# A delta-rule inverse on 32x32 diagonal quarters instead of 64x64 halves

**Profiler page.** The page is one execution under the profiler, slowest core; times in us unless marked ns, Lnnn a source line. Parts: engine busy times, 40 slices in busy tenths (PEclk is TensorE's granted clock), DMA queues, the critical chain, the costliest instruction groups (busy, mean ns, idle before and its releaser), DMA issues. The chain is left out here.

```text
span 2822.8 us, 43559 instructions
## 1 busy us (share of the span) xinstructions
PE 2466.0 (87%) x17203; PEld 1979.8 (70%) x17203; DVE 1232.4 (44%) x2200; ACT 1029.5 (36%) x1445; POOL 650.4 (23%) x521
## 2 busy tenths in 40 slices
PE   8989799969987976888869999998996979999991
PEld 7966456649976875877747888886545747878870
DVE  1043366645516645444331111110445027888876
ACT  1000166753223325445501111110011227777763
POOL 2231044442332215444201111110003410011002
PEclk9989689989997987999957999999996989999995
DMA  4353700021100004000140111111112039999977
GB/s 138 83 167 106 187 27 2 1 86 45 45 10 6 2 10 162 31 24 24 35 168 34 45 45 45 45 37 67 54 75 92 1 119 368 406 395 402 401 301 269
DMA packets 88352, 321.64 MB, mean 114 GB/s; under 512 B 14893, under 2 KB 36029, under 8 KB 68277
## 3 DMA queue, kind: packets, MB, share of 16 engines
q1 hardware_dynamic: 66854, 265.94, 25.9%
q10 hardware_dynamic: 12752, 28.14, 3.0%
q0 software_dynamic: 8608, 25.65, 2.6%
HBM read 281.14 MB, written 42.74 MB: 115 GB/s over the span
## 5 line engine op out<-in xcount | busy, mean ns | idle before, releaser
L2774 DVE TENSOR_TENSOR ex_low<-ex_raw,ex_high 128x2048 fp32r<-128x2048 f32 x138 | 308.0, 2285 | 20.4 <-ACT ex_high L2770 19.8
L2770 ACT ACTIVATE ex_high<-ex_raw 128x2048 fp32r<-128x2048 f32 x138 | 256.3, 1910 | 23.6 <-ACT o L2964 15.2
L173 PE MATMUL ps<-hx_high,mg_wg 128*128 128x344 f32 x576 | 191.7, 333 | 6.9 <-POOL mg_wg L2296 6.9
L175 PE MATMUL ps<-hx_low,mg_wg 128*128 128x344 f32 x576 | 185.2, 322 | 0.0
L174 PE MATMUL ps<-hx_high,mg_wg 128*128 128x344 f32 x576 | 185.0, 321 | 0.0
L1036 POOL TENSOR_SCALAR np_z<-np_z,np_sm 128x640 f32<-128x640 f32 (+12 forms) x128 | 125.3, 1003 | 232.2 <-DVE np_sm L1002 232.2
L2314 PE MATMUL ps<-o,hx_wb 128*128 128x344 f32 x576 | 170.4, 453 | 0.0
L2785 PE MATMUL ps<-ex_high,ex_xh 128*128 128x512 f32 x368 | 150.8, 410 | 8.3 <-DVE ex_xl L3008 8.3
L2296 POOL TENSOR_TENSOR mg_wg<-hx_raw,mg_wg 128x1024 fp32r<-128x1024 f32 x24 | 56.4, 2354 | 429.5 <-ACT mg_wg L2324 429.5
L2786 PE MATMUL ps<-ex_high,ex_xl 128*128 128x512 f32 x368 | 147.6, 401 | 0.0
L2787 PE MATMUL ps<-ex_low,ex_xh 128*128 128x512 f32 x368 | 147.4, 401 | 0.0
(11 more groups left out here) (574 smaller groups left out, 5859.9 us busy)
## 6 DMA issues: line engine op xcount, KB each, us to landing
ex_raw<-in_w_eg SPq DMA_DIRECT2D x46, 1024.0 KB, 7.2
ex_raw<-in_w_eu SPq DMA_DIRECT2D x46, 1024.0 KB, 9.4
ex_raw<-in_w_ed SPq DMA_DIRECT2D x46, 1024.0 KB, 9.7
hx_raw<-in_w_mg SPq DMA_DIRECT2D x24, 512.0 KB, 3.6
scratch_s_rows<-o ACTq DMA_DIRECT2D x23, 512.0 KB, 8.3
dnp_w<-in_w_dn SPq DMA_DIRECT2D x16, 512.0 KB, 3.3
hg_raw<-in_w_hg SPq DMA_DIRECT2D x16, 512.0 KB, 3.3
ns_pg<-in_cache SPq DMA_DIRECT2D x32, 192.0 KB, 2.8
```

What stands on the lines that cost most here:

```text
L173: pe.matmul(out, w[:, 0, k, :], x.high[:, k, tokens], start=first, stop=False)
L175: return pe.matmul(out, w[:, 0, k, :], x.low[:, k, tokens], start=False, stop=final)
L2770: act.activation(self.high[:, q], self.raw[:, q], ACT.Copy).then_inc(self.high_done[q], 1)
L2774: eng.tensor_tensor(self.low[:, q], self.raw[:, q], self.high[:, q], ALU.subtract).then_inc(self.low_done[q], 1)
```

**Old kernel.**

| | us |
|---|---|
| median of 3 runs (2818.6 to 2829.59) | 2828.96 |
| the profiled execution, own time | 2825.06 |
| its span | 2822.8 |
| TensorE busy, whole span | 2466.0 (87%) |
| VectorE busy, whole span | 1232.4 (44%) |
| ScalarE busy, whole span | 1029.5 (36%) |
| first and last matmul of level 6 (L1409) start | 908.6, 1033.3 |
| VectorE X update (L1573), 40 of them | 16.7 |
| VectorE Y update of levels 1 to 4 (L1575), 32 of them | 13.2 |
| GpSimd masks (L1500), 40 of them | 33.5 |
| ScalarE copies of W at 128 rows (L1473), 40 of them | 14.6 |

**Task.**

```python
A = jnp.where(strict, jnp.einsum('bhtk,bhsk->bhts', kb, kc) * dec, 0.0)
Tm = lax.linalg.triangular_solve(eye + A, jnp.broadcast_to(eye, A.shape), left_side=True, lower=True)
u = Tm @ (vc * bc[..., None])
w = Tm @ (kb * jnp.exp(G)[..., None])
v_new = u - w @ S
attn = jnp.einsum('bhtk,bhsk->bhts', qc, kc) * dec
o = (qc * jnp.exp(G)[..., None]) @ S + attn @ v_new
S = S * jnp.exp(G[..., -1])[..., None, None] + jnp.einsum(
    'bhtk,bhtv->bhkv', kc * jnp.exp(G[..., -1:] - G)[..., None], v_new)
```

**Modification.** The diagonal blocks are kept as four 32x32 quarters, packed as 128 rows by 4 heads x 32 columns. Levels 1 to 4 run four matmuls of 32x32 per head and operand where two of 64x64 stood. Level 4 scatters its result with seven narrower VectorE operations per lane: into XL (lower 64 rows of X), the third quarter of X, and the four diagonal blocks of the full Y. Level 5 computes only the blocks between quarters of one half: half as many rows of X are filled (one pair), both pairs of Y. Level 6 is as before but reads XL. ScalarE's "turn" copies four 128-column quarters, two blocks for level 5 and the corner for level 6 (seven operations where three stood), VectorE's "third" four 128-column products where two of 256 stood. GpSimd masks four levels instead of five. Y and XL are zeroed whole at the start.

```diff
-        RA = R - 1
+        RA = R - 2
 # TensorE, W
-                        if l < R:
+                        if l <= RA:
                             pe.wait_ge(s[f"atm{L}"], na)
                             for h in range(H4):
-                                for r in halves:
-                                    mm = pe.matmul(ps[r, 2 * L, hh(h)], atm[na % 2][r, L, hh(h)], X[r, e, L, hh(h)], start=True, stop=True)
+                                for r in quads:
+                                    mm = pe.matmul(ps[r, 2 * L, hq(h)], atm[na % 2][r, L, hq(h)], X[r, e, L, hq(h)], start=True, stop=True)
+                        elif l < R:
+                            for h in range(H4):
+                                for b, (lo_, hi_) in enumerate(pairs):
+                                    x11 = X[lo_, e, L, hq(h)] if b else as4(XL[lo_, e, L])[:, h, lo_]
+                                    mm = pe.matmul(ps[hi_, 2 * L, hq(h)], ATq[lo_, e, L, hq(h)], x11, start=True, stop=True)
 # TensorE, Y W and W Y
-                        if l < R:
+                        if l <= RA:
                             for h in range(H4):
-                                for r in halves:
-                                    pe.matmul(ps[r, 2 * L, C // 2 + h * HALF:C // 2 + (h + 1) * HALF], Yh[r, e, L, hh(h)], Wm[r, L, hh(h)], start=True, stop=True)
+                                for r in quads:
+                                    pe.matmul(ps[r, 2 * L, behind(h)], Yq[r, e, L, hq(h)], Wm[r, L, hq(h)], start=True, stop=True)
...
+                        elif l < R:
+                            lo_, hi_ = pairs[0]
+                            for h in range(H4):
+                                pe.matmul(ps[hi_, 2 * L, behind(h)], as4(Y[hi_, e, L])[:, h, hi_], Wm[hi_, L, hq(h)], start=True, stop=True)
+                            for h in range(H4):
+                                for lo_, hi_ in pairs:
+                                    mm = pe.matmul(ps[lo_, 2 * L + 1, hq(h)], Wm[hi_, L, hq(h)], as4(Y[hi_, e, L])[:, h, hi_], start=True, stop=True)
 # ScalarE, "turn"
-                    for b, r in enumerate(halves):
-                        act.activation(as4(AT[r, e, L]), as4(ps[r, ONE, :])[:, :, halves[b]], ACT.Copy)
+                    for r in quads:
+                        act.activation(as4(AT[r, e, L]), as4(ps[r, ONE, :])[:, :, r], ACT.Copy)
+                    for lo_, hi_ in pairs:
+                        act.activation(as4(ATq[lo_, e, L]), as4(ps[lo_, ONE, :])[:, :, hi_], ACT.Copy)
 # VectorE, "third"
-                    for b, r in enumerate(halves):
-                        y = dve.tensor_tensor(as4(X[r, e, L]), as4(A[r, L])[:, :, halves[b]], mid(first_lower[r], H4), ALU.mult)
+                    for r in quads:
+                        y = dve.tensor_tensor(as4(X[r, e, L]), as4(A[r, L])[:, :, r], mid(first_lower[r], H4), ALU.mult)
 # VectorE, X and Y of a level
-                        if l < R:
-                            dve.tensor_tensor(X[:, e, L], X[:, e, L], ps[:, 2 * L, C // 2:C], ALU.subtract)
-                        if l < R - 1:
-                            y = dve.tensor_tensor(Yh[:, e, L], Yh[:, e, L], ps[:, 2 * L + 1, 0:C // 2], ALU.subtract)
+                        new_x, new_y = ps[:, 2 * L, C // 2:C // 2 + C // 4], ps[:, 2 * L + 1, 0:C // 4]
+                        if l < RA:
+                            dve.tensor_tensor(X[:, e, L], X[:, e, L], new_x, ALU.subtract)
+                            y = dve.tensor_tensor(Yq[:, e, L], Yq[:, e, L], new_y, ALU.subtract)
+                        elif l == RA:
+                            for r in quads[0:2]:
+                                dve.tensor_tensor(as4(XL[r, e, L])[:, :, r], as4(X[r, e, L]), as4(new_x[r]), ALU.subtract)
+                            r = quads[2]
+                            dve.tensor_tensor(X[r, e, L], X[r, e, L], new_x[r], ALU.subtract)
+                            for r in quads:
+                                y = dve.tensor_tensor(as4(Y[r, e, L])[:, :, r], as4(Yq[r, e, L]), as4(new_y[r]), ALU.subtract)
                         elif l < R:
-                            for b, r in enumerate(halves):
-                                y = dve.tensor_tensor(as4(Y[r, e, L])[:, :, halves[b]], as4(Yh[r, e, L]), as4(ps[r, 2 * L + 1, 0:C // 2]), ALU.subtract)
+                            lo_, hi_ = pairs[0]
+                            dve.tensor_scalar(as4(XL[hi_, e, L])[:, :, lo_], as4(new_x[hi_]), -1.0, None, ALU.mult)
+                            for lo_, hi_ in pairs:
+                                y = dve.tensor_scalar(as4(Y[lo_, e, L])[:, :, hi_], as4(new_y[lo_]), -1.0, None, ALU.mult)
```

More of the change, by code:

```diff
@@ L52 @@
 LEV = 7
-HALF = P // 2
+HALF, QUAD = P // 2, P // 4
 FINE = 5
@@ L1270, in deltanet_prompt @@
         sb = lambda n, sh: ctx.enter_context(nc.sbuf_tensor(f"dp_{n}", sh, F32))
-        masks = sb("masks", [P, 2 + LEV - 1, HALF])
+        masks = sb("masks", [P, 2 + LEV - 2, QUAD])
         lo = sb("lo", [P, P])
         dec, A = (sb(n, [P, 2, C]) for n in ("dec", "A"))
-        Wm, atm0, atm1 = (sb(n, [P, 2, C // 2]) for n in ("Wm", "atm0", "atm1"))
-        X, Yh, AT = (sb(n, [P, 2, 2, C // 2]) for n in ("X", "Yh", "AT"))
-        ATo = sb("ATo", [HALF, 2, 2, C // 2])
+        Wm = sb("Wm", [P, 2, C // 2])
+        atm0, atm1 = (sb(n, [P, 2, C // 4]) for n in ("atm0", "atm1"))
+        X, Yq, AT, ATq = (sb(n, [P, 2, 2, C // 4]) for n in ("X", "Yq", "AT", "ATq"))
+        ATo, XL = (sb(n, [HALF, 2, 2, C // 2]) for n in ("ATo", "XL"))
         Y, at, qg, kd, bv = (sb(n, [P, 2, 2, C]) for n in ("Y", "at", "qg", "kd", "bv"))
@@ L1286, in deltanet_prompt @@
         as4 = lambda t: t.rearrange("p (h x) -> p h x", h=H4)
-        halves = [slice(b * HALF, (b + 1) * HALF) for b in range(2)]
-        lower, upper = halves
+        hq = lambda h: slice(h * QUAD, (h + 1) * QUAD)
+        behind = lambda h: slice(C // 2 + h * QUAD, C // 2 + (h + 1) * QUAD)
+        quads = [slice(b * QUAD, (b + 1) * QUAD) for b in range(4)]
+        pairs = [(quads[0], quads[1]), (quads[2], quads[3])]
+        lower, upper = slice(0, HALF), slice(HALF, P)
         ident, first_lower, masked = masks[:, 0, :], masks[:, 1, :], lambda l: masks[:, 2 + l, :]
         R = LEV - 1
-        RA = R - 1
+        RA = R - 2
         NP = NBLK // 2
@@ L1316, in _ @@
         def _(sp):
-            sp.dma_start(masks[:], dr["halves"]).then_inc(s["in"], 16)
+            sp.dma_start(masks[:], dr["quads"]).then_inc(s["in"], 16)
             sp.dma_start(lo[:], dr["lo"]).then_inc(s["in"], 16)
@@ L1401, in _ @@
                             pe.wait_ge(s[f"XYs{L}"], n - 1)
-                        if l < R:
+                        if l <= RA:
                             pe.wait_ge(s[f"atm{L}"], na)
                             for h in range(H4):
-                                for r in halves:
-                                    mm = pe.matmul(ps[r, 2 * L, hh(h)], atm[na % 2][r, L, hh(h)], X[r, e, L, hh(h)], start=True, stop=True)
+                                for r in quads:
[5 more added lines that the diff above has]
+                                    mm = pe.matmul(ps[hi_, 2 * L, hq(h)], ATq[lo_, e, L, hq(h)], x11, start=True, stop=True)
                         else:
                             for h in range(H4):
-                                mm = pe.matmul(ps[upper, 2 * L, hh(h)], ATo[:, e, L, hh(h)], X[lower, e, L, hh(h)], start=True, stop=True)
+                                mm = pe.matmul(ps[upper, 2 * L, hh(h)], ATo[:, e, L, hh(h)], XL[:, e, L, hh(h)], start=True, stop=True)
                         mm.then_inc(s[f"Wm{L}"], 1)
@@ L1414, in _ @@
                         pe.wait_ge(s[f"Wc{L}"], n)
-                        if l < R:
+                        if l <= RA:
                             for h in range(H4):
-                                for r in halves:
-                                    pe.matmul(ps[r, 2 * L, C // 2 + h * HALF:C // 2 + (h + 1) * HALF], Yh[r, e, L, hh(h)], Wm[r, L, hh(h)], start=True, stop=True)
+                                for r in quads:
+                                    pe.matmul(ps[r, 2 * L, behind(h)], Yq[r, e, L, hq(h)], Wm[r, L, hq(h)], start=True, stop=True)
                             for h in range(H4):
-                                for r in halves:
-                                    mm = pe.matmul(ps[r, 2 * L + 1, hh(h)], Wm[r, L, hh(h)], Yh[r, e, L, hh(h)], start=True, stop=True)
+                                for r in quads:
+                                    mm = pe.matmul(ps[r, 2 * L + 1, hq(h)], Wm[r, L, hq(h)], Yq[r, e, L, hq(h)], start=True, stop=True)
+                        elif l < R:
[5 more added lines that the diff above has]
+                                    mm = pe.matmul(ps[lo_, 2 * L + 1, hq(h)], Wm[hi_, L, hq(h)], as4(Y[hi_, e, L])[:, h, hi_], start=True, stop=True)
                         else:
@@ L1471, in _ @@
                         act.wait_ge(s[f"Wm{L}"], p * R + l)
```

(25 more changed lines are left out.)

**Effect.** Change in run time: +0.55%.

The changed kernel takes 2839.88 us (median of 7 runs, 2836.03 to 2845.92), the kernel before 2824.88 us in the same number of runs: a ratio of 1.0055, with a 95% interval of 1.004 to 1.0071. By the medians it is 15.0 us slower, and outside the range that was given.

A forecast was written before the change was run, and what follows sets the result against it. The prediction took TensorE as the limit within a level and VectorE at the handover between levels. Savings of 8.6 us less 1.8 and 1 gave about 6 us, so 2824 us, range 2812 to 2837 us.

The forecast's parts named there:

- TensorE's groups get shorter: Levels 1 to 3 of four pairs: 32 small records replace 16, saving 0.12 us per group, 0.7 us per level, 8.6 us.
- Levels 4 and 5 come out even: Level 4 to 5 handover: narrow VectorE operations add 1.1 us per lane, delaying TensorE by about what both levels saved.
- The longer turn: End of a pair: four more ScalarE operations delay the next pair some 0.6 us, three times; first preparation about 1 us.
- The other side: Rival: longer TensorE waits at level 4 and pair's end halve its clock; about 2838 us; slower by over 0.5% given 0.12.

**Why the prediction was wrong.**

The prediction was 2824 us, some 5 us less than the first runs of the kernel before, with 2812 to 2837 us as the range; the kernel took 2839.88 us, 15.0 us more than the kernel before in the same number of runs.

The main cause is VectorE's scatter at the end of level 4: seven operations of 0.28 us per lane where two of 0.41 us stood, in a place where TensorE can't start level 5 without them. TensorE stood idle there for 11.2 us in four pairs (0.3 us before), and levels 4 and 5 took 55.4 us instead of 44.6 us. With these operations moved from VectorE to ScalarE, behind the hand-over, and the rest of the change kept, the two levels took 45.6 us and the kernel's ratio to the kernel before fell from 1.0055 to 1.0015. With four narrow operations added per lane to the kernel before, it became slower by the ratio 1.0024 and its stage by 8.4 us. This accounts for the larger part of the loss. It does not account for the savings that failed to come: without the scatter on its path the kernel was still no faster than before.

- *TensorE's groups get shorter, 0.7 us per level, 8.6 us in levels 1 to 3.* Half right. In the three later pairs these levels fell from 71.5 to 63.9 us, 0.84 us a level: the pace was 9 ns a record, better than the 10.8 ns assumed. In the first pair, which has no recurrence to run in between, they grew from 15.5 to 19.3 us: 2.9 us of stops inside groups, and half the clock for 12.2 us, before for none. Net gain 3.8 us, not 8.6 us.
- *Levels 4 and 5 come out even, since VectorE takes back what TensorE saves.* This is the step that failed. The size of the narrow operations was right (0.28 us), and so was that TensorE already waited for the last of them. But VectorE serves the two lanes one after the other, and TensorE waited for each: 5.1 us for the first lane and 6.1 us for the second in the four pairs. The saving set against this did not come: in level 5 TensorE had half its clock for 25.1 us (before for none), and with the wait removed the two levels still took 45.6 us against 44.6 us. So 10.8 us were lost where zero was entered. The Trainium skill, "TensorEngine Tiling (Array Packing)", section "Performance Considerations", warns that after a speedup by tiling the copy out of PSUM may become the bottleneck; the waits of 1.57 and 1.65 us in the second pair agree, though here the copy out also grew, from two operations to seven.
- *The longer turn costs 0.6 us at each pair's end and 1 us at the start.* Not seen: from level 6 on the pairs took 39.1 us against 39.7 us, the first preparation 22.3 us in both.
- *The other side: longer waits drop the clock, 2838 us.* This came close in size. Time at 1.2 GHz went from 42.6 to 89.2 us. But the waits are not the whole reason: with the wait in front of level 5 removed it was 104.5 us. Nor does the clock explain the loss by itself: with added matmuls that nobody reads, which brought the time at 1.2 GHz down to 38.1 us, the changed kernel was still slower, by the ratio 1.0042, while the kernel before, filled in a similar way, got a little faster (0.9987). That the forecast time of this rival was nearly met is therefore in part luck.
- *Not in the prediction at all: the supply of instructions.* Stops inside groups cost 5.8 us after, 8.6 us with the scatter off the path and 10.5 us with the waits filled, and none in the kernel before: what is saved elsewhere runs into them. It is shown that they come 254 to 256 records apart, or a multiple of that, that they move with the count of records when matmuls are added ahead, and that each ends 2.2 to 2.9 us after a 16 KB packet of instructions starts. That removing them would make the quarters pay was not tried, as no run changed the supply alone.

What stays open: the stages of the two first traces differ by 6.4 us, other traces of the same two stages by up to 11 us, the medians by 15.0 us, and those of the changed kernel with 32 unread matmuls added behind the stage by 10.6 us. The part behind the stage varies by 12 us between traces, and no run tied it to the change.

**What to carry to other kernels.**

Where one engine's groups end and the next group waits for another engine, count that other engine's operations at this place before cutting work into smaller pieces: operations that only move a result into its place belong after the hand-over, if another engine has the time. Here this took back 8.7 of the 15.0 us, by the medians. Smaller matmul tiles multiply the instructions; look in the trace for stops in the middle of groups of equal matmuls and count the records between them. Where TensorE only waits, a few matmuls that nobody reads can hold its clock up: in the kernel before, four at the start of each pair shortened the stage from 193.5 us (190.8 to 193.5 us over four traces) to 182.6 us, though only 3.5 us of it showed in the medians.

**What the runs showed of the hardware.**

- A record of a 64x64 tile took 29 ns with 64 moving columns and 29 ns with 32; one of a 32x32 tile with 32 columns, four tiles at a time, took 9 ns (0.28 us per 32), all at full clock.
- In dense stretches of the changed kernel TensorE got 254 or 255 records in 3.5 us from stop to stop (885.88 to 889.33 us, 971.38 to 974.93 us), 27 ns for a weight load and its matmul, and each stop ended 2.2 to 2.9 us after a 16 KB packet of instructions started. 64x64 groups, at 29 ns, never stopped; 32x32 groups, at 9 ns, did.
- TensorE fell to 1.2 GHz even where it was busy nearly all the time: with 64x32 matmuls it was busy for 259.4 of 274.4 us by the profile and had half its clock for 123.0 us.
